# Which partition a routed token's slot gets, in the expert stage of a decoder layer

**Trace summary.** One profiled execution on the slowest core, in us unless ns is written; L12 is line 12 of the kernel. 1 busy time (PEld: TensorE's weight loads), 2 busy tenths in 40 slices (PEclk: granted clock), 3 DMA queues, 4 the chain that ended last, 5 costly groups with the idle time before them and its releaser, 6 DMA issues.

```text
span 1728.8 us, 28256 instructions
## 1 busy us (share of the span) xinstructions
PE 1651.4 (96%) x11778; PEld 1485.7 (86%) x11778; DVE 993.7 (57%) x1533; ACT 777.8 (45%) x1038; POOL 328.5 (19%) x317
## 2 busy tenths in 40 slices
PE   6999999999998999999999899699999999999996
PEld 5999999999998998989999788588888888777774
DVE  5312412177764443233665432779999898888884
ACT  6222211133333333333311122377878787777774
POOL 0000311100010112111011400013332323322322
PEclk9999999999999999999999999799999999999998
DMA  6312523212133323466843423699999999999992
GB/s 194 115 72 104 178 85 120 104 49 99 55 138 114 101 94 103 135 202 195 306 129 106 126 110 110 254 367 369 375 367 378 373 383 377 364 368 366 368 352 59
DMA packets 127428, 357.17 MB, mean 207 GB/s; under 512 B 24690, under 2 KB 84658, under 8 KB 102179
## 3 DMA queue, kind: packets, MB, share of 16 engines
q1 hardware_dynamic: 103346, 308.32, 49.1%
q0 software_dynamic: 23952, 47.03, 8.9%
HBM read 321.50 MB, written 85.30 MB: 235 GB/s over the span
## 4 chain that ended last, share of the span: by engine, by line
PE 77%; DMA 14%; DVE 4%; ACT 2%; issue 2%; POOL 1%; SPq 0%; POOLq 0%; DVEq 0%; ACTq 0%
PE ps L826 15%; PE ps L827 14%; PE ps L828 14%; DMA part<-w_gate 10%; PE ps L1239 4%; PE ps L1241 3%; PE ps L1240 3%; DMA part<-w_down 3%; DVE part L2094 2%; PE ps L1262 2%; PE ps L1264 2%; PE ps L1263 2%; PE ps L1146 2%; PE ps L1148 2%; PE ps L1147 2%; PE ps L975 2%
## 5 line engine op out<-in xcount | busy, mean ns | idle before, releaser
L826 PE MATMUL ps<-part,part 128*128 128x256 f32 (+2 forms) x1784 | 557.7, 313 | 11.6 <-DVE part L1876 7.3
L827 PE MATMUL ps<-part,part 128*128 128x256 f32 (+2 forms) x1784 | 543.6, 305 | 0.0
L828 PE MATMUL ps<-part,part 128*128 128x256 f32 (+2 forms) x1784 | 543.6, 305 | 0.0
L2094 DVE TENSOR_TENSOR part<-part,part 128x2048 fp32r<-128x2048 f32 x192 | 438.9, 2290 | 77.8 <-ACT part L1525 75.0
L1525 ACT ACTIVATE part<-part 128x2048 fp32r<-128x2048 f32 x192 | 368.2, 1918 | 138.1 <-PE ps L1241 54.9
L826 PEld LDWEIGHTS ps<-part,part 128*128 128x128 f32 x1784 | 342.4, 192 | 18.3 <-DVE part L1876 9.2
L827 PEld LDWEIGHTS ps<-part,part 128*128 128x128 f32 x1784 | 342.8, 192 | 0.0
L828 PEld LDWEIGHTS ps<-part,part 128*128 128x128 f32 x1784 | 342.2, 192 | 0.0
L1239 PE MATMUL ps<-part,part 128*128 128x512 f32 x512 | 205.4, 401 | 7.6 <-DVE part L2103 6.4
L1241 PE MATMUL ps<-part,part 128*128 128x512 f32 x512 | 200.6, 392 | 0.0
L1240 PE MATMUL ps<-part,part 128*128 128x512 f32 x512 | 200.5, 392 | 0.0
(11 more groups left out here) (229 smaller groups left out, 2027.1 us busy)
## 6 DMA issues: line engine op xcount, KB each, us to landing
part<-w_gate SPq DMA_DIRECT2D x64, 1024.0 KB, 22.1
part<-w_up SPq DMA_DIRECT2D x64, 1024.0 KB, 22.4
part<-w_down SPq DMA_DIRECT2D x64, 1024.0 KB, 23.5
part<-w_in SPq DMA_DIRECT2D x25, 1024.0 KB, 5.3
part<-x_prompt SPq DMA_DIRECT2D x16, 512.0 KB, 4.4
gate_scratch<-part POOLq DMA_DIRECT2D x32, 192.0 KB, 2.7
part<-gate_scratch SPq DMA_DIRECT2D x4, 1088.0 KB, 7.9
out_sample_k_w<-cache_k_w SPq DMA_DIRECT2D x8, 512.0 KB
```

What stands on the lines that cost most here:

```text
L826: mm(out, lhs[0](k), rhs[0](k), start=(k == 0), stop=False)
L827: mm(out, lhs[0](k), rhs[1](k), start=False, stop=False)
L828: last = mm(out, lhs[1](k), rhs[0](k), start=False, stop=(k == n - 1))
L2094: tt(elo[:, off % NSPL, :], eraw[(6 * b + off) % NRAW], ehi[:, off % NSPL, :].bitcast(F32), ALU.subtract)\
```

**Timings so far.**

| | before |
|---|---|
| median of 3 | 1731.44 us (1729.72 to 1736.53) |
| the profiled execution: its own time, its span | 1730.59 us, 1728.8 us |
| TensorE busy | 1651.4 us (96%) |
| VectorE busy | 993.7 us (57%) |
| ScalarE busy | 777.8 us (45%) |
| GpSimd busy | 328.5 us (19%) |
| hardware DMA queue (weights and other loads) | 308.32 MB, 49.1% of 16 engines' span |
| software DMA queue (GpSimd's) | 47.03 MB, 8.9% |

**Reference program.**

```python
def channel_mix(h, norm_g, w_gr, b_gr, w_er, b_er, w_gate, w_up, w_down):
    xn = rmsnorm(h, norm_g).reshape(b * s, d)
    ...
    top_v, top_i = lax.top_k(le, TOP_K_INNER)            # 2 of the 8 experts of the token's group
    wt = p_grp[:, None] * jax.nn.softmax(top_v, axis=-1)
    eid = grp[:, None] * EXPERTS_PER_GROUP + top_i
    y = grouped_experts(xn, eid.reshape(-1), wt.reshape(-1), w_gate, w_up, w_down)
    return h + y.reshape(b, s, d)

def expert_block(args):                                  # d = 1024, hidden 512, 32 experts
    hid = jax.nn.silu(xblk @ w_gate[e]) * (xblk @ w_up[e])
    return hid @ w_down[e]
```

**Patch.** Rank r of an expert now goes to partition r // 2 when r is even and to 64 + r // 2 when it is odd: the constants that the one-hot compare reads hold 2 * (p % 64) + p // 64 at partition column p instead of p. The column compare of the overflow blocks gets constants of its own, and the arena shrinks by 20 words. At the end SyncE, not GpSimd, waits for the scatters of the 32 experts, and GpSimd reads the number of overflow blocks in the last turn of its loop, ahead of the last pair of scatters.

```diff
-(..., CEPS, CONE, CIOTA, CID, CEND) = np.cumsum(
-    [..., TILES, 1, P, P, 2 * TILES]).tolist()
+(..., CEPS, CONE, CRANK, COVER, CID, CEND) = np.cumsum(
+    [..., TILES, 1, P, P, OVER, 2 * TILES]).tolist()
...
-    c[:, CIOTA:CIOTA + P] = np.arange(P)
+    c[:, CRANK:CRANK + P] = 2 * (p % 64) + p // 64
+    c[:, COVER:COVER + OVER] = NE + np.arange(OVER)
...
-    NA = 50520
+    NA = 50500
...
         sp.wait_ge(s("all_stored"), 1)
+        sp.wait_ge(s("y_st"), 32 * NE)
...
-            tt(in_row[:, 2 * t0:2 * t1, :], cst[:, CIOTA:CIOTA + P].unsqueeze(1).to_broadcast([P, 2 * n, P]),
+            tt(in_row[:, 2 * t0:2 * t1, :], cst[:, CRANK:CRANK + P].unsqueeze(1).to_broadcast([P, 2 * n, P]),
...
-        iota = lambda a, w: cst[:, CIOTA + a:CIOTA + a + w].unsqueeze(1).to_broadcast([P, 2 * TILES, w])
+        const = lambda a, w: cst[:, a:a + w].unsqueeze(1).to_broadcast([P, 2 * TILES, w])
...
             if b == 3:
                 pool.wait_ge(s("h_out0"), 16 * NTILE)
                 pool.wait_ge(s("h_out1"), 16)
+            if b == NE + 2:
+                pool.wait_ge(s("table_ready"), 3)
+                nover = pool.value_load(obe[0:1, OVER:OVER + 1], min_val=0, max_val=OVER)
             if b >= 3:
                 pool.wait_ge(s("y_read"), b - 2)
                 add_rows(tabp[:, b - 3:b - 2], tabt[:, b - 3:b - 2])
-        pool.wait_ge(s("table_ready"), 3)
-        nover = pool.value_load(obe[0:1, OVER:OVER + 1], min_val=0, max_val=OVER)
         with pool.If(nover > 0):
...
-        pool.wait_ge(s("y_st"), 32 * NE)
         pool.sem_inc(s("all_stored"), 1)
```

More of the change, by code:

```diff
@@ L66 @@
 CHUNK_T = [(2, 3, 4), (5, 6, 7), (0, 1)]
-(CI, CROPEC, CROPES, CBD, CREP, CTRIL, CCODE4, CCODE8, CE128, CTHR, CBLK, CVALID, CEPS, CONE, CIOTA, CID, CEND) = np.cumsum(
-    [0, P, TILES * 16, TILES * 16, NB, NSAMP, P, NEG, EGE, NE, 8, OVER, TILES, 1, P, P, 2 * TILES]).tolist()
+(CI, CROPEC, CROPES, CBD, CREP, CTRIL, CCODE4, CCODE8, CE128, CTHR, CBLK, CVALID, CEPS, CONE, CRANK, COVER, CID, CEND) = np.cumsum(
+    [0, P, TILES * 16, TILES * 16, NB, NSAMP, P, NEG, EGE, NE, 8, OVER, TILES, 1, P, P, OVER, 2 * TILES]).tolist()
 (BI, BPO, BPAIR, BS0, BS1, BS2, BLT, BONE, BLS, BLI, BEND) = np.cumsum(
@@ L2063, in _ @@
         each = lambda y, w: y.rearrange("p t j -> p (t j)").unsqueeze(2).to_broadcast([P, 2 * TILES, w])
-        iota = lambda a, w: cst[:, CIOTA + a:CIOTA + a + w].unsqueeze(1).to_broadcast([P, 2 * TILES, w])
+        const = lambda a, w: cst[:, a:a + w].unsqueeze(1).to_broadcast([P, 2 * TILES, w])
         def over_onehot(half):
             lo, hi = TILES * half, TILES * half + TILES
-            own.done(tt(in_row[:, lo:hi, :], iota(0, P)[:, lo:hi, :], each(R["rowf"], P)[:, lo:hi, :], ALU.is_equal))
+            own.done(tt(in_row[:, lo:hi, :], const(CRANK, P)[:, lo:hi, :], each(R["rowf"], P)[:, lo:hi, :], ALU.is_equal))
         def over_column():
-            step(tt(in_col, iota(NE, OVER), each(R["blkf"], OVER), ALU.is_equal))
+            step(tt(in_col, const(COVER, OVER), each(R["blkf"], OVER), ALU.is_equal))
             step(tt(num_over, in_col, cst[:, CID:CID + 2 * TILES].unsqueeze(2).to_broadcast([P, 2 * TILES, OVER]), ALU.mult))
```

**Forecast.** It took TensorE to bound the middle of the expert stage and unevenly spread weight loads its end. From 1731 us, 12 us for balanced loads and under 1 us for the moved wait gave 1719 us, between 1710 and 1731.

**After the run.** The edit saved 1.1% of the run time.

The changed kernel takes 1711.07 us (median of 6 runs) against 1730.8 us before: the ratio is 0.9887, with a 95% interval of 0.9868 to 0.9906, 19.7 us less (the 1730.8 are the median of 6 runs as well). It lies inside the predicted range and beyond the 12 us that were forecast.

The account below looks back on a forecast made before the run.

Parts of the forecast that it names:

- What bounds the stage: Expert stage: TensorE sets 17.75 us per expert mid-stage, weight loads 18.81 near the end; faster loads give back at most 15 us.
- Why the loads ended late: Drain after 1684 us: rate falls from 353 to 99 GB/s because some of 16 DMA engines, picked by partition, carry more.
- The size: Last weight loads: 2.25 MB at 353 GB/s takes 6.4 us, so balanced loads end 13 us earlier; 12 us taken.
- The end: After the last scatter at 1718.10 us: the moved wait gains under 1 us.
- The strongest way to the other side: DMA stragglers slow whatever their rows, or indirect rows already dealt evenly: time stays at 1731 us; within 0.5% given 0.25.

**Why the prediction was right in its direction and short in its size.**

The main cause is that the rows gathered and scattered for the experts were unevenly spread over the 16 DMA engines that also bring the weights. With 68 filled slots on average at partitions 0 to 67, a 1 MB weight load issued between 1500 and 1600 us took 26 to 28 us in the median to land and an expert 18.81 us; with the slots spread the load took about 16 us, and an expert 17.77 us, which is TensorE's own pace.

The semaphore events in the traces show the unevenness itself. Each weight load is reported by 16 arrivals, as many as there are DMA engines. Of the loads that landed between 1500 and 1600 us before the change, eight arrivals came close together, 20.8 to 21.9 us ahead of the last (medians), and the other eight straggled behind them. The three other kernels that measured slow (the old placement with the new wait; the filled slots at partitions 64 to 127; both halves alike, but only partitions whose number has bit 4 clear) show the same eight, 20.5 to 21.9 us ahead. With the change even the first arrival is only 10.3 us ahead of the last, and with every second partition filled 8.0 us.

With the old placement and the new wait the kernel took 1728.93 us, ratio 0.9983 (0.997 to 0.9995). So of the 19.7 us gained the wait and the earlier read of the overflow count give 0.9 to 5.2 (1.3 at the end of the trace), and the placement most of the rest.

The steps of the prediction:

- What bounds the stage: it said that TensorE sets 17.75 us per expert in the middle and the loads 18.81 us near the end, and that faster loads can give back about 15 us at most. Right: between the same transposes in the middle of the stage and the last scaling of an expert's result the time fell by 15.6 us, from 402.5 to 386.9, and the loads left the chain (DMA 14% of it before, 2% after). The same stretch took 402.2 to 405.9 us in the three other slow kernels and 387.3 with every second partition filled.
- Why the loads ended late: it read the falling rate at the end (235, 148, 99 GB/s) as engines of unequal load, and supposed that the partition picks the engine. The runs bear it out. Filled slots at partitions 64 to 127, and the few beyond 64 at 0 to 3, measured 0.9995 of the time before (0.9981 to 1.0009): either half alone is slow. Slots that alternate between the halves but fill only the partitions whose number has bit 4 clear measured 0.999 (0.9972 to 1.0008): slow too. Every second partition measured 0.9898 (0.9873 to 0.9923): fast. One rule fits all five placements, those of the kernel before and of the changed one included: an engine serves four neighbouring partitions and the four that lie 32 above them, so a placement is fast when each such group of eight holds about four of the first 64 ranks, and slow when half of the groups hold eight and half none. Blocks of eight neighbouring partitions do not fit, as the change itself would leave half of them nearly empty and is fast; partition modulo 16 does not fit, as every second partition would then be slow.
- This rule is that of the Trainium skill, page "DMA: Bandwidth & Descriptors", section "The descriptor swizzle", which gives it for a transfer over 128 partitions: engine = 8 * (partition >> 6) + ((partition >> 2) & 7). The runs agree for indirect DMAs with a row per partition (1711 and 1714 us balanced, 1727 to 1731 us not), but do not single it out. If the choice goes by bits of the partition number, the runs fix that bits 6 and 4 (the 64s and the 16s) count and bits 5 and 0 do not; every placement uses both values of bits 1 to 3 alike, so which two of these make up the four bits that tell 16 engines apart stays open. The trace does not name the engine of a packet either, so whether the partition picks the engine itself or another part of the rows' path is not shown.
- The size, the step that failed: it took the bytes left in the drain and divided them by 353 GB/s, the rate just before, so that balanced loads would end 13 us earlier, and took 12 of it. Measured from the same transposes in the middle of the stage, the last weight load landed 20.4 us earlier (371.4 us after them, before 391.8). The sum balanced only the drain, as if the backlog at its start would be the same, but the balanced loads gained through the whole stage: from 1424 to 1597 us, at the same granted clock of 1.00, the DMA engines moved 374 and 366 GB/s before and 387 and 384 after. The rate in the sum mattered little (2.25 MB at 384 GB/s take 5.9 us, not 6.4), nor did a slip in it: the slices from 1684 to 1703 us add up to 1746 and not 1696, 0.2 us. With the loads out of the way TensorE set the pace, and the stage gained 15.6 us, the whole of what it had lost to them.
- The end: it gave the moved wait under 1 us, somewhat too little. From the last scaling to the end of the span 2.0 us went. With the old placement and the new wait the stretch from the start of the last scatter to the end was 9.4 us, against 10.7 before and 8.7 with both parts, so 1.3 us come from the wait and the earlier read of the overflow count together, and 0.7 go with the placement (9.3 and 9.4 with the other two slow placements, 8.4 with every second partition filled). The wait and the earlier read were not run apart.
- What it did not count, and what the runs do not tie to the change: the profile after has its first gather 1.9 us earlier, and from there to the transposes in the middle it is 1.5 us shorter (200.95 against 202.42). With the old placement and the new wait the first gather also started that early (1107.40 us), and with the filled slots at partitions 64 to 127, a slow placement, that stretch took the same 200.95 us. So neither can be put down to the placement; their cause stays open.
- The strongest way to the other side was that the stragglers are slow whatever they carry. They are not: the time follows the placement. But a few engines lag even with balanced rows: after the change, 49 to 93 GB/s still trickle in for some 9 us after the rate has fallen from 393. TensorE no longer waits for them: the last weight load lands at 1679.9 us and ScalarE takes it up at 1684.5.

**What to carry to other kernels.**

When a transfer fills only part of its partitions, ask which DMA engines that part belongs to, and choose the partitions so that all engines get the same number of rows; it costs nothing where an index table or a constant decides the placement. A rate that falls in steps at the end of a stream of loads, and a time to landing that climbs from load to load, were the signs of uneven engines here, even where the mean DMA share read 1.0. The climb alone is no proof, as it stays, smaller, with balanced rows. The time to landing also shows in advance how much slack is left: here the wait began when it reached 27 us, about the 28 us that ten buffers of 1 MB last at 374 GB/s.

**What the runs showed of the hardware that was not expected.**

The software queue moves little: 15.37 MB of 181.42 MB between 1200 and 1700 us before, 8.5%. Spread unevenly, it still cost 1.06 of 18.81 us per expert, 5.6%, which with the eight late arrivals of each load fits that nearly all of it fell on half of the engines.

Balanced rows do not make the engines even. In the changed kernel the time to landing still climbs, from 7.8 us between 1200 and 1300 us to 19.8 between 1600 and 1660, and the drain ends in a low tail; with every second partition filled it climbs only to 13.7 us. Of the 16 arrivals of a load that lands after 1600 us in the changed kernel, twelve come within 1.7 us, and the last two trail the twelfth by 10 and 12 us (medians). What keeps some engines behind was not tried, and with TensorE setting the pace it costs nothing here.
